# Layer 0's start: modulation tiles in pairs, value tiles summed chunk by chunk

## The diff under test

Layer 0's modulation tiles go in the order 4, 0, 5, 1, 6, 2, 7, 3, so each pair completes two chunks of h. Six value tiles (four of P, two of S) hold a PSUM bank each and take each chunk's matmuls when that chunk of h is there; the weights of values are fetched as of the first of them. x comes in quarters of two chunks, block 0 by SyncE's queue ahead of the constants, blocks 1 and 2 by GpSimd's. The squares of the first norms are split between VectorE and ScalarE, eight slots, and summed by eight matmuls with ones instead of by additions on VectorE and one matmul. Bias tables of layer 0 wait for the norm sums of S. Planned times of all stages and some lags are new.

In the core of the diff below, the hunks are, in order: plan, tiles, the norm sums and first values of TensorE, the norm squares of ScalarE, the first loads of GpSimd and of SyncE, and the bias tables' loads.

```diff
+FIRST_MOD = (4, 0, 5, 1, 6, 2, 7, 3)
+MOD_AT = (16.9, 19.9, 35.0, 38.0, 41.1, 44.2, 47.3, 50.4)
+FIRST_AT = 26.0
+FIRST_V = (("P", 0), ("P", 1), ("P", 2), ("P", 3), ("S", 0), ("S", 1))
+def mod_order(l):
+    return FIRST_MOD + tuple(range(8, 24)) if l == 0 else tuple(range(24))
...
-    q0=(42.0, 105.0), c0=(106.0, 130.0), c1=(136.0, 198.5), c2=(205.0, 230.0), h0P=(114.0, 147.0), o0P=(184.1, 199.9), h0S=(156.0, 345.0),
+    q0=(52, 110),
+    c0=(101.0, 125.0),
...
-    for pair in (((GP, 0), (GS, 0)), ((GS, 1),)):
-        for w in range(2):
-            for G, k in pair:
-                st += [(("qk", G.name, 0, w, k, j), 1.95) for j in range(4)]
-        for G, k in pair:
-            st += [(("v", G.name, 0, 4 * k + t), 1.75) for t in range(4)]
+    for x, nt in enumerate(FIRST_MOD):
+        T["ada", 0, nt] = MOD_AT[x]
+    for c in range(8):
+        for g, late in (("P", 0.9), ("S", 2.9)):
+            T["fv", g, c] = max(MOD_AT[c // 2 * 2 + 1] + late + 0.9 * (c % 2), FIRST_AT)
+    for g, vt in FIRST_V:
+        T["v", g, 0, vt] = T["fv", g, 7] - 1.3
+    st = [(("v", "S", 0, t), 1.75) for t in (2, 3)]
+    for w in range(2):
+        for G in (GP, GS):
+            st += [(("qk", G.name, 0, w, 0, j), 1.95) for j in range(4)]
+    for w in range(2):
+        st += [(("qk", "S", 0, w, 1, j), 1.95) for j in range(4)]
+        st += [(("v", "S", 0, 4 + 2 * w + t), 1.75) for t in range(2)]
...
-                    add("WC", ("wv", own, l, n), ("even_w_in", l // 2, n), T["v", fi, l, 0], T["v", g, l, la.nt - 1] + 2, ("v", g, l, la.nt - 1))
+                    add("WC", ("wv", own, l, n), ("even_w_in", l // 2, n), T["v", fi, l, 0] if l else T["fv", "P", 0], T["v", g, l, la.nt - 1] + 2, ("v", g, l, la.nt - 1))
...
+                if first(N):
+                    for c in range(8):
...
+                        for w in after("pe", ("nsq",) + N + (c,)):
+                            pe.wait_ge(*w)
+                        i = mm(bank(b), ones[:], FSQ[c], c == 0, c == 7)
...
+            def first_values():
+                held = {}
+                for c in range(8):
+                    for G in (GP, GS):
+                        yield T["fv", G.name, c]
+                        for w in after("pe", ("h", G.name, 0, 1, 0, c), *([("tile", "wv", "PS", 0, n) for n in range(2)] if c == 0 else [])):
+                            pe.wait_ge(*w)
+                        for g, vt in FIRST_V:
+                            if g != G.name:
+                                continue
...
+                            for n in range(2):
+                                i = mm(bank(held[lab])[:, n * 256:(n + 1) * 256], hT[:, c, t0:t0 + 128], tile("wv", "PS", 0, n)[:, c, :],
+                                       c == 0 and n == 0, c == 7, True)
...
+                        if c % 2 == 0:
+                            continue
+                        yield SQT[N][c]
+                        for w in after("act", ylab(G, l, which, k, c), ("nsum", "P", 0, 1, 0) if G is GS else None):
+                            act.wait_ge(*w)
+                        act.activation(out=FSQ[c], in_=yT[:, c, blk(G.tbs[k])], func=AF.Square).then_inc(*done("norm squares", "nsq", *N, c))
...
-                for tb in range(3):
-                    yield X_AT[tb]
-                    pool.dma_start(out=yT[:, :, blk(tb)], in_=xin[:, tb].rearrange("p (c t) -> p c t", c=8)).then_inc(*landed("x%d loaded" % tb, "x", tb, mb=2.0))
+                for tb in (1, 2):
+                    for q in range(4):
+                        yield X_AT[tb]
+                        pool.dma_start(out=yT[:, 2 * q:2 * q + 2, blk(tb)], in_=xin[:, tb, q * 1024:(q + 1) * 1024].rearrange("p (c t) -> p c t", c=2)).then_inc(
+                            *landed("x%d%d loaded" % (tb, q), "x", tb, q, mb=0.5))
...
-                yield -3.0
-                sp.dma_start(out=cst[:], in_=cpk).then_inc(*landed("constants loaded", "cst"))
+                for q in range(4):
+                    yield -3.0 + 0.1 * q
+                    sp.dma_start(out=yT[:, 2 * q:2 * q + 2, blk(0)], in_=xin[:, 0, q * 1024:(q + 1) * 1024].rearrange("p (c t) -> p c t", c=2)).then_inc(
+                        *landed("x0%d loaded" % q, "x", 0, q))
+                    if q == 0:
+                        sp.dma_start(out=cst[:], in_=cpk).then_inc(*landed("constants loaded", "cst"))
...
-                        for w in after("sp", *before, *(free_tables(l) if l else [])):
+                        for w in after("sp", *before, *(free_tables(l) if l else [("nsum", "S", 0, 1, 0)])):
```

More of the change, by code:

```diff
@@ L23 @@
 STEP = dict(pe=0.0, act=0.04, dve=0.04, pool=0.04, sp=0.0)
-LATE = dict(pe=0.33, act=0.28, dve=0.25, pool=0.3, sp=0.1)
-ROWS = 0.2
-WAIT = dict(pe=0.1, act=0.1, dve=0.1, pool=0.1, sp=0.1)
+LATE = dict(
+    pe=0.33,
+    act=0.28,
+    dve=0.25,
+    pool=0.3,
+    sp=0.1,
+)
+ROWS = 0.2
+WAIT = dict(
+    pe=0.1,
+    act=0.1,
+    dve=0.104,
+    pool=0.1,
+    sp=0.1,
+)
 US = {
@@ L252, in schedule @@
                     queue[0] = max(queue[0], t + 1.3) + 3.25 * book.load[x]
-                over[x] = queue[0] + 1.6 if e == "pool" else t + 5.0
+                over[x] = queue[0] + 1.6 if e == "pool" else (X_IN[x[2]] if x[0] == "x" else t + 5.0)
             else:
@@ L336 @@
 SPAN = dict(
-    q0=(42.0, 105.0), c0=(106.0, 130.0), c1=(136.0, 198.5), c2=(205.0, 230.0), h0P=(114.0, 147.0), o0P=(184.1, 199.9), h0S=(156.0, 345.0),
[L338 to L344, removed]
-)
+    q0=(52, 110),
+    c0=(101.0, 125.0),
+    c1=(131.0, 193.5),
+    c2=(200.0, 225.0),
+    h0P=(108.9, 141.9),
+    o0P=(176.8, 194.9),
+    h0S=(151.0, 339.8),
+    mP=((211.5, 379.8), (645.3, 936.7), (1217.9, 1499.5), (1757.4, 2054.4)),
+    mS=((379.7, 648.2), (941.7, 1217.8), (1490.8, 1759.1), (2052.8, 2266.8)),
+    aP=(None, (392.5, 628.1), (954.7, 1194.9), (1516.5, 1735.3)),
+    aS=(None, (658.2, 921.8), (1215.8, 1480.8), (1759.1, 2039.4)),
+    aA=((12.2, 41.9), (275.0, 354.8), (816.7, 906.7), (1375.8, 1457.5)),
+    aB=((73.0, 120.8), (414.2, 554.2), (953.2, 1096.7), (1537.6, 1657.5)),
+    aC=((152.5, 169.1), (567.7, 626.0), (1116.7, 1176.7), (1665.3, 1725.3)),
+)
+FIRST_MOD = (4, 0, 5, 1, 6, 2, 7, 3)
[4 more added lines that the diff above has]
+    return FIRST_MOD + tuple(range(8, 24)) if l == 0 else tuple(range(24))
 def lay(T, span, steps):
@@ L416, in plan @@
     T = {}
-    st = []
-    for pair in (((GP, 0), (GS, 0)), ((GS, 1),)):
-        for w in range(2):
-            for G, k in pair:
-                st += [(("qk", G.name, 0, w, k, j), 1.95) for j in range(4)]
-        for G, k in pair:
-            st += [(("v", G.name, 0, 4 * k + t), 1.75) for t in range(4)]
+    for x, nt in enumerate(FIRST_MOD):
[12 more added lines that the diff above has]
+        st += [(("v", "S", 0, 4 + 2 * w + t), 1.75) for t in range(2)]
     lay(T, SPAN["q0"], st)
@@ L493, in plan @@
         for part, n0, n1 in (("aA", 0, 8), ("aB", 8, 20), ("aC", 20, 24)):
-            lay(T, SPAN[part][l], [(("ada", l, nt), 1.0) for nt in range(n0, n1)])
+            if l or part != "aA":
+                lay(T, SPAN[part][l], [(("ada", l, nt), 1.0) for nt in range(n0, n1)])
     return T
@@ L499 @@
 LAG = dict(
-    nsq=3.2, sum=2.3, shift=1.0, qks=2.9, qkr=3.71, qkn=5.0, av=3.38, ls=3.11, lr=3.6, ln=4.57, ks=1.9, kr=2.98, kt=1.74,
-    qt=6.0, qr=2.4, qn=3.4, pm=1.76, tab=5.0,
-)
-X_AT = (-2.0, 5.0, 60.0)
-N_AT = {("S", 0, 1, 0): (18.6, 26.0, 40.0), ("S", 0, 1, 1): (62.0, 66.0, 68.0)}
+    nsq=3.05,
+    sum=2.2,
+    shift=1.0,
+    qks=2.9,
+    qkr=3.71,
+    qkn=5.0,
+    av=3.75,
+    ls=3.04,
+    lr=3.35,
+    ln=4.78,
+    ks=1.9,
+    kr=2.98,
+    kt=1.74,
+    qt=6.07,
+    qr=2.4,
+    qn=3.4,
+    pm=1.76,
+    tab=5.0,
+)
+X_AT = (None, 8.5, 60.0)
+X_IN = (6.5, 8.2, 9.9, 11.6)
+N_AT = {("S", 0, 1, 1): (62.0, 66.0, 68.0)}
 N_WC, N_WB = 6, 4
@@ L679, in program @@
         banks = rings["banks"] = Banks((placed or {}).get("banks", {}), over)
-        rSQf, rSQn, rSQ, rRN, rRS, rNT, rSM, rRC = ring("SQf", 2), ring("SQn", 2), ring("SQ", 2), ring("RN", 1), ring("RS", 2), ring("NT", 2), ring("SM", 4), ring("RC", 2)
+        rSQn, rSQ, rRN, rRS, rNT, rSM, rRC = ring("SQn", 2), ring("SQ", 2), ring("RN", 1), ring("RS", 2), ring("NT", 2), ring("SM", 4), ring("RC", 2)
         def view(lo, shape, dt=F32):
@@ L838, in program @@
         first = lambda N: N in (("P", 0, 1, 0), ("S", 0, 1, 0))
-        squares_ring = lambda N: rSQf if first(N) else rSQn
+        FSQ = slots(14080, 8, (128, 512), BF16)
         def square_slot(ring, N, c):
@@ L845, in square_slot @@
             return ring.put(1 - q, ("nsq",) + N + (c,), ("added",) + N + (c,))
-        X0 = {0: 10.0, 1: 46, 2: 66.0}
-        H0 = 38.0
+        X0 = {0: 7.0, 1: 26.0, 2: 66.0}
         tms = slots(0, 8, (128, 512))
@@ L868, in program @@
                 if first(N):
-                    sq = max(y - c * 0.9 + 1.6, sq + (0.7 if c % 2 else 1.2))
+                    sq = max(y + 0.3, sq + 0.4)
```

(83 more changed lines are left out.)

## The computation

```python
def ada_mod(s, w, b):                 # six vectors of 1024, per group
    m = (s @ w + b)[:, None, :]
    return jnp.split(m, 6, axis=-1)

def modulate(x, g, shift, scale):
    return rms_norm(x, g) * (1 + scale) + shift
...
sh1p, sc1p, g1p, sh2p, sc2p, g2p = ada_mod(s_ctx, ada_w[l], ada_b[l])
hp = modulate(yp, norm1_g[l], sh1p, sc1p)
hs = modulate(ys, norm1_g[l], sh1s, sc1s)
...
bg, cg, xa, q, k, v = jnp.split(h @ w_in, 6, axis=-1)   # even_w_in, six parts of 512
```

## Baseline

| | before |
|---|---|
| time, median of 3 runs | 2283.93 us |
| lowest run | 2282.0 us |
| span of the profiled execution, slowest core | 2280.6 us (the eight cores: 2270.1 to 2280.6) |
| TensorE (PE) busy | 2181.9 us, 96% |
| VectorE (DVE), ScalarE (ACT), GpSimd (POOL) busy | 53%, 48%, 17% |
| chain that ended last | PE 89%, DMA 3%, issue 3%, ACT 2%, DVE 2% |
| PE waiting for `arena<-ada_w`, 0 to 120 us | 41.2 us, 8 times, longest 17.9 us |

### Its profile

One profiled execution on the slowest core, in us unless ns is written; L12 is line 12 of the kernel. 1 busy time (PEld: TensorE's weight loads), 2 busy tenths in 40 slices (PEclk: granted clock), 3 DMA queues, 4 the chain that ended last, 5 costly groups with the idle time before them and its releaser, 6 DMA issues.

```text
span 2280.6 us, 40464 instructions; the slowest of 8 cores (2270.1 to 2280.6 us)
## 1 busy us (share of the span) xinstructions
PE 2181.9 (96%) x13746; PEld 1097.5 (48%) x14002; DVE 1216.2 (53%) x2075; ACT 1096.4 (48%) x1741; POOL 390.2 (17%) x687
## 2 busy tenths in 40 slices
PE   2999999999999999999999999999999999999999
PEld 1554344455544655454444544444554455544444
DVE  5556646564458623744446455574544773254444
ACT  2856633432437488542234645553243666843110
POOL 3111113111114301211012101121111340011000
PEclk9999999999999999999999999999999999999999
DMA  9967579967773646789475666777767545455444
GB/s 195 188 112 137 99 123 150 164 111 126 120 127 62 115 84 111 131 155 161 79 126 97 115 119 123 127 126 141 131 107 126 91 80 102 75 88 107 75 75 120
DMA packets 89270, 267.86 MB, mean 117 GB/s; under 512 B 18288, under 2 KB 23792, under 8 KB 89072
## 3 DMA queue, kind: packets, MB, share of 16 engines
q0 software_dynamic: 76544, 245.17, 63.3%
q1 hardware_dynamic: 12528, 20.09, 2.7%
HBM read 492.41 MB, written 11.67 MB: 221 GB/s over the span
## 4 chain that ended last, share of the span: by engine, by line
PE 89%; DMA 3%; issue 3%; ACT 2%; DVE 2%; POOL 0%; ACTq 0%; DVEq 0%; another core or an unknown queue 0%; POOLq 0%; SPq 0%
PE psall L954 89%; DMA arena<-ada_w 1%; DMA WC<-mlp_w 1%; DMA WC<-ada_w 1%; PE psall L1330 0%; ACT RS L1571 0%; ACT arena L1664 0%; DMA arena<-rpbx 0%; ACT RS L1575 0%; DVE arena L2081 0%; DVE arena L1955 0%; ACT arena L1560 0%; DVE yT L1941 0%; PE psall L1424 0%; DVE NT L1923 0%
## 5 line engine op out<-in xcount | busy, mean ns | idle before, releaser
L954 PE MATMUL psall<-arena 128*128 128x512 bf16 (+10 forms) x4855 | 754.7, 305 | 19.0 <-DVE arena L1988 4.5
L954 PE MATMUL psall<-hT,WC 128*128 128x512 bf16 x2521 | 607.1, 381 | 15.7 <-DVE hT L1935 2.9
L954 PEld LDWEIGHTS psall<-arena 128*128 128x128 bf16 (+2 forms) x4920 | 365.4, 97 | 385.1 <-issue 51.0
L1941 DVE SCALAR_TENSOR_TENSOR yT<-psall,mod,yT 128x512 f32<-128x512 f32 x480 | 358.1, 749 | 327.9 <-PE psall L954 319.9
L954 PE MATMUL psall<-hT,arena 128*128 128x512 bf16 x2021 | 469.2, 379 | 3.9 <-DVE mod L1869 0.4
L1955 DVE SCALAR_TENSOR_TENSOR arena<-psall,arena 128x512 bf16<-128x512 f32 x384 | 264.0, 689 | 360.6 <-ACT arena L1560 358.7
L1560 ACT ACTIVATE arena<-psall 128x512 bf16<-128x512 f32 x384 | 228.6, 596 | 420.8 <-PE psall L954 416.1
L954 PEld LDWEIGHTS psall<-hT,WC 128*128 128x128 bf16 x2608 | 248.1, 98 | 299.1 <-issue 28.0
L954 PE MATMUL psall<-arena,WC 128*128 128x512 bf16 x1364 | 329.5, 379 | 7.5 <-DMA WC<-mlp_w 2.0
L954 PEld LDWEIGHTS psall<-hT,arena 128*128 128x128 bf16 x2072 | 200.0, 98 | 231.7 <-issue 2.4
L1522 ACT ACTIVATE SQn<-yT 128x512 bf16<-128x512 f32 x176 | 110.4, 627 | 202.5 <-DVE yT L1941 152.8
(11 more groups left out here) (136 smaller groups left out, 1317.6 us busy)
## 6 DMA issues: line engine op xcount, KB each, us to landing
WC<-mlp_w POOLq DMA_DIRECT2D x128, 512.0 KB, 6.9
arena<-mlp_w POOLq DMA_DIRECT2D x128, 512.0 KB, 6.1
WC<-ada_w POOLq DMA_DIRECT2D x76, 512.0 KB, 7.5
WC<-even_w_in POOLq DMA_DIRECT2D x36, 512.0 KB, 9.3
arena<-ada_w POOLq DMA_DIRECT2D x20, 512.0 KB, 14.3
WC<-even_w_out POOLq DMA_DIRECT2D x16, 512.0 KB, 7.8
WC<-odd_w_in POOLq DMA_DIRECT2D x16, 512.0 KB, 7.2
WC<-odd_w_out POOLq DMA_DIRECT2D x16, 512.0 KB, 8.0
```

The lines of the kernel that those rows point to most:

```text
L954: return pe.matmul(out, lhsT=lhsT, rhs=rhs, start=first, stop=last, skip_group_check=shared)
L1941: dve.scalar_tensor_tensor(out=yT[:, n, blk(tb)], in0=x, scalar=mod[:, l, gate + n, G.m:G.m + 1], in1=yT[:, n, blk(tb)], op0=ALU.mult, op1 ...
```

## Forecast, written ahead of the run

TensorE was taken to bound the kernel nearly everywhere, but transfers to set the start in the first 50 us. 9.6 less 6 gives 3.6 us gained, perhaps 1 more, about 1 lost: 4 us less, 2280 us, range 2273 to 2287.

## On the chip

Slower: a run takes 0.54% more time than it did.

| | before | after |
|---|---|---|
| time, median | 2282.97 us (4 runs) | 2293.76 us (4 runs) |
| ratio to before, 95% interval | 1 | 1.0054 (1.0042 to 1.0066) |
| span of the profiled execution, slowest core | 2280.6 us | 2292.1 us |
| mean granted clock, lowest to highest of the eight cores | 0.998 to 1.000 | 0.992 to 0.996 |

A forecast was written before the change was run, and what follows sets the result against it.

The forecast's parts named there:

- x by its own queue gives part back: Layer 0's start: x on its own queue offsets part of the delay from two value weight tiles, 2.6 to 3.8 us each.
- The last modulation tile lands at about 50.5 us, and the dense projections start near 56 us: Layer 0's start: last modulation tile moves from 46.5 to about 50.5 us; query and key projections start 6 us later.
- Three quarters of the value matmuls fit into the waits for modulation tiles: First 50 us, TensorE: three quarters of 96 value matmuls (9.6 us) fit into waits of 2 to 3 us between modulation tiles.
- The last pair's value matmuls take 2.4 us or somewhat more, at 0.100 us each: After the last modulation tile: 24 value matmuls of 256 columns take 2.4 us or somewhat more before the dense projections.
- Six value tiles leave the dense stretch; less the later start, 3.6 us are gained: Layer 0's dense stretch: six of twelve value tiles leave, 9.6 us, less a start 6 us later, gaining 3.6 us.
- The first sixteen dense matmuls give another 1 us back: Start of the dense projections: matmuls that took 0.36 us against 0.24 later may give 1 us when values run ahead.
- About 1 us may be lost from 80 to 120 us, where weights are wanted sooner: From 80 to 120 us, DMA share 1.00 to 1.03: weights wanted sooner may cost about 1 us.
- What the start gains is carried to the end: After the start: TensorE is busy 19.95 of 20 us from 60 to 80 us, so the gain lasts to the end.
- The other side: extra tiles and x crowd the DMA, 2287 us: Layer 0's start: crowded DMA lands the last modulation tile past 54 us and later weights late, giving about 2287 us.
- each tile runs as it lands: First 50 us before the change: TensorE multiplies only eight modulation tiles, each on landing, with waits of 2 to 3 us.

## Afterwards

### Why the prediction was wrong

The prediction said 4 us faster; the kernel became 0.54% slower (1.0042 to 1.0066), some 12 us.

The main cause is the move of block 0 of x, the tokens of P, from the head of GpSimd's queue to SyncE's. With that one move put back, the kernel took 1.0011 times the time before (1.0001 to 1.0021) instead of 1.0054; with that one move made in the kernel before, 1.0063 (1.0042 to 1.0085). Both kept the order of work on TensorE, VectorE and ScalarE, so little else was in play: only the constants, which share SyncE's queue, land some 4 us apart, and in the change they were there (8.4 us) before the first modulation tile that needs them (12.4 us). The last quarter of x landed at 30.2 us instead of 13.5 for the whole block, because the two queues share the same DMA engines: with GpSimd's queue held back, the same four transfers landed by 12.6 us, and the kernel took 1.0023 times the time before (1.0012 to 1.0034). The Trainium skill, page "DMA: Bandwidth & Descriptors", section "Issuing engines are not separate DMA queues", says that transfers of all issuing engines run on the same 16 DMA engines and interleave, so that a second issuer saves issue time only. The trace agrees with it: the DMA share was 1.00 to 1.04 from 10 to 50 us in both kernels, with one full queue and with two.

The lower granted clock after the change (0.992 to 0.996 instead of 0.998 to 1.000) is not the cause. The kernel before with x moved lost as much at 0.997 to 0.999, and with x put back some 10 us returned at 0.989 to 0.995.

Step by step:

- **x by its own queue gives part back.** This is the step that failed, and its sign was wrong. It counted x as load taken off GpSimd's queue and forgot that x was the first thing needed. GpSimd's queue did win time at its head: the first modulation tile landed at 12.4 us instead of 17.6. But x, on which the norm and all of h hang, came 17 us later. And at the last modulation tile nothing was given back: it landed at 51.9 us with x by SyncE's queue and at 51.1 us with x at the head of GpSimd's (medians of the eight cores, from the traces' landings).
- **The last modulation tile lands at about 50.5 us, and the dense projections start near 56 us.** It landed at 52.7 us in the profiled core, 2 us late, and was no longer what set the start. TensorE works in order, and the modulation tiles stood behind norm sums and value matmuls that waited for x. The last one ran at 65.8 us, 13 us after its landing, and the dense projections started at 77.2 us. With x back on GpSimd's queue they started at 68.6 us.
- **Three quarters of the value matmuls fit into the waits for modulation tiles.** This put the round trips at nothing. Even with x back on GpSimd's queue the last modulation tile, landed at 50.4 us, ran at 55.7 us, behind value matmuls that waited for h from the other engines.
- **The last pair's value matmuls take 2.4 us or somewhat more, at 0.100 us each.** The first eight took 1.03 us (0.13 each), and the other sixteen ran in a burst of forty-eight, which holds two more tiles of S, of 6.72 us (0.14 each): an estimate of 3.3 us from these rows. Of the earlier pairs most ran slower still, sixteen in 3.57 us or 0.22 each, after TensorE had waited 1 to 5 us between bursts. The prediction took a mean over dense stretches.
- **Six value tiles leave the dense stretch; less the later start, 3.6 us are gained.** The size is near, once x is in time: with the chunked values the kernel took 1.0011, without them 1.0029 times the time before, about 4 us, with intervals that overlap a little. That is partly luck: the start of 56 us that the sum rests on never came (68.6 us). In the change as made no gain shows: 1.0054 with the chunked values, 1.0058 without, with intervals that overlap.
- **The first sixteen dense matmuls give another 1 us back.** They took 3.62 us instead of 5.79, 2.2 us less.
- **About 1 us may be lost from 80 to 120 us, where weights are wanted sooner.** The transfers were not the limit there (DMA share 0.63 and 0.57), and more was lost: from 100 to 120 us TensorE was busy 16.50 us instead of 19.85 and waited 3.1 us for squares from ScalarE.
- **What the start gains is carried to the end.** What the start lost was carried: 11.9 us at the first output projection and 11.9 us at the last write.
- **The other side: extra tiles and x crowd the DMA, 2287 us.** It had the crowding, and named the wrong victim. It watched the modulation tiles, and the loss came through x; the time was 7 us above what it gave.

With x put right the kernel is still not faster than before, although the values earn some 4 us: with the values taken out as well, what is left of the change cost 0.29% (1.0017 to 1.0041), some 7 us. Part of the reason showed in the trace. Block 2 of x was asked for at 9.8 us before; with x put right GpSimd asked for it at 52.9 us, behind an h that it had to wait for, and it landed at 79.5 instead of 65.3 us. From 90 to 110 us TensorE fell about 6 us behind: it waited 3.3 us for squares from ScalarE, which stood behind that block's norm, and ran a part at the lower clock (0.91 granted there). Asked for earlier, the block landed at 66.1 us and that gap closed, yet the time stayed at 1.0011 (1.0000 to 1.0022). Its orders were laid out anew, and later stages gave back most of what was won. What the pairing and the new order cost or earn each was not separated.

### What to carry to other kernels

Here a transfer at the head of a full queue landed nearly as soon as with the other queue held (13.5 against 12.6 us), and moved to a second queue it got only a share (30.2 us). Where the DMA engines are busy all the time, ask first which transfer the longest chain hangs on, and put that one ahead of the others in one queue (some 10 us came back here), or hold the others (some 7 us). A bound read from a wait ("each tile runs as it lands") holds only as long as what stands ahead of that tile in the engine's order is ready sooner; check that for every operand that the change moves.

### What the runs showed of the hardware

- SyncE's queue had 26.2% and GpSimd's 67.3% of the 16 engines' time in the first 35 us of the changed kernel; both had work until x's last quarter landed at 30.2 us. The four quarters of x took up to 27 us from issue to landing, and with GpSimd's queue held at most 10 us.
- The granted clock reads 1.00 from 40 to 50 us in both kernels, but the trace's first record of the clock begins at 54.4 us before and at 59.7 us after, so that column says nothing there. The times of the matmuls do: eight 512-column matmuls took 3.57 us from 41.2 us on (0.45 each), and eight took 1.89 us (0.24 each) in the dense stretch behind. By that the first stretch ran near the 1.2 GHz level and the second near 2.4 GHz; TensorE had been busy 4.3 of the 20 us ahead of the first. In the start of these runs the time of the matmuls says more of the clock than the column does.
